# Norm gains as per-partition columns in the turned copies, a first weight tile in two transfers, and a first value product with four accumulators

## The chip, the cores and the metric

The kernel runs on all eight cores of one Trainium2 chip, one program, the same instructions on each. The number that counts is the device time in microseconds (us) of the slowest core. TensorE (PE) multiplies, ScalarE (ACT) and VectorE (DVE) copy and do elementwise work, GpSimd (POOL) has a few elementwise steps, and SyncE (SP) issues nearly all the DMAs from one queue, in the order in which they are written. Every engine runs its own instruction list in order; the lists meet at semaphores, placed by hand.

## The reference, cut to what matters

The layer is a hybrid decoder block on a sequence of 512 tokens with model width 1024:

```
h   = rmsnorm(x, norm_pre_mix)            # x * rsqrt(mean(x*x) + eps) * gain
p   = h @ w_in                            # split into xa, ga, q, fz, v, og, gate_a, gate_b
ya  = rg_lru(conv(xa)) * gelu(ga)
yb  = norm(hgrn2(q, fz, v)) * silu(og)
x   = x + rmsnorm((sigmoid(gate_a)*(ya@Wa) + sigmoid(gate_b)*(yb@Wb)) @ w_out)
x   = x + rmsnorm(conv_ffn(rmsnorm(x)))
```

Only the first line and the columns `v` of the second are touched. `rmsnorm` scales each token by a scalar of that token (`rs`) and each of the 1024 channels by a gain of that channel.

## The kernel before, in words

Each core owns 64 output tokens and computes its own window of the sequence: 512 tokens in four blocks of 128 (t = 0 to 3), with the tokens past the window at zero. The matrix products are done in three passes over rounded parts: an operand is split into a high part (`_hi`) and the rest (`_lo`), and hi x hi, lo x hi and hi x lo are accumulated in one PSUM bank. `v` is needed for all 512 tokens; `q`, `ga`, `og` and the gates only for the 66 tokens that a core owns or borders on.

**The opening.** For each block t, ACT takes the mean square of `x_in` and its inverse root (`x_rms`: lines 605, 607, 609). DVE multiplies the tokens by that scalar and by the gain (`h_scale`, line 930) into `h_tm`. The gain is a row of 1024 numbers; PE spreads it over the 128 partitions beforehand by a product with a row of ones into two PSUM banks (line 1239). PE turns the block into channel-major order with eight transposes (`turn`, line 1226) into two PSUM banks of four 128-column blocks each; ACT copies each bank as `h_hi` (`turn_hi`, line 614) and DVE takes the difference as `h_lo` (`turn_lo`, line 937).

**The value product v0.** Its weights come in two tiles of 1 MB (`v0a`: channels 0 to 511, `v0b`: 512 to 1023). The split of `v0a` is done by DVE (lines 947 and 877), that of `v0b` by ACT (`split_hi`, line 595) and DVE (`split_lo`, line 877). `v_product` (lines 1249, 1250, 1254) goes token block by token block over two PSUM banks (2 and 3) in turn: for a block t, four channel blocks of `v0a` with the high part of the weights (two products each), four with the low part, the turn of block t+1, and the same with `v0b`. A bank is used again when ACT has copied it out (`v_tile`, line 633).

**What follows.** PE goes on with `q` (`own_product`): own tokens into bank 2 (line 1265), then, after a wait, halo tokens into bank 3 (line 1275). Both waits are of the form `own_read >= READ[prior]`, and for `q` the priors are `("v0.2", "v0.3")`: the halo part starts after ACT has copied out the value block t = 3. Then come the heads, the first with tile `P0`. ACT's own order at this point is written out by hand:

```
v_tile(0, 2)
nc.scalar.preload_act_table_set(SET_SIG)
split_hi(TILE["P0"])
v_tile(0, 3)
```

`split_hi` waits for the transfer of its tile. The weights go through a ring of seven 1 MB buffers; the first seven tiles (`v0a`, `v0b`, four tiles of `q`, `P0`) and the four blocks of x have no buffer to wait for. SP issues them one after the other, with the gain, the parameters `pv`, the recurrent weights `lru_w` (1 MB) and the mask `valid` (256 KB, one row of 2 KB read for each partition) among them; `P0` is the last of them.

Of the kernel before, what the change touches and what calls it, by code (L numbers as in the profile page):

```python
# [152 lines left out]
def layer(nc, x, mask_in, wts, par, lru, gains, out):  # L153
    ctx = ExitStack()
    with ctx:
# [45 lines left out]
        zero_col = new("zero_col", [P, 1])  # L201
        ident = new("ident", [P, P])
# [80 lines left out]
        early, _ = over(off_xc)  # L283
        g_row = early("g_row", [1, D])
        ones_row = early("ones_row", [1, P])
# [24 lines left out]
        B_GAIN = 6  # L310
# [17 lines left out]
        g_spread = sem("g_spread")  # L328
# [131 lines left out]
        ALL_CONSTS = 11  # L460
# [4 lines left out]
        def _(sp):  # L465
# [66 lines left out]
        def _(pool):  # L532
# [6 lines left out]
            G.memset(ones_row[:, :], 1.0).then_inc(consts_made, 1)  # L539
# [13 lines left out]
            pool.wait_ge(g_spread, 1)  # L553
# [32 lines left out]
        def _(act):  # L586
# [33 lines left out]

            act.wait_ge(hi_ready, 1)
            split_hi(TILE["v0b"])
            turn_hi(1)
# [3 lines left out]
            def v_tile(g, t):  # L627

                if t < NT - 1:
                    act.wait_ge(part_done, (NT - 1) * g + t + 1)  # L630
                else:
                    act.wait_ge(tile_done, TILE[f"v{g}b"] + 1)
                A(v_tm[:, KT * g:KT * g + KT, t, :], bank[B_OWN + t % 2][:, :].rearrange("p (h c) -> p h c", c=P), ACT.Copy)\  # L633
                    .then_inc(own_read, 1)
# [74 lines left out]
            act.wait_ge(h_scaled, 2 * 2)  # L709
            v_tile(0, 0)  # L710
            turn_hi(2)
# [160 lines left out]
        def _(dve):  # L872
# [49 lines left out]
            def h_scale(t):  # L922
# [10 lines left out]
            def turn_lo(t, blocks=range(2)):  # L933
                for b in blocks:
                    dve.wait_ge(h_hi_ready, 2 * t + b + 1)
                    part = (slice(None), slice(4 * b, 4 * b + 4), slice(P * t, P * t + P))
                    V.tensor_tensor(h_lo[part], bank[B_TURN[t] + b][:, :].rearrange("p (a c) -> p a c", c=P),
                                    h_hi[part].bitcast(F32), ALU.subtract).then_inc(h_ready, 1)
# [18 lines left out]
            for b in range(2):  # L957
                V.tensor_copy(h_own[:, KT * b:KT * b + KT, :],
                              bank[B_TURN[NT - 1] + b][:, :].rearrange("p (a c) -> p a c", c=P)[:, :, LAST:P])\
                    .then_inc(h_own_ready, 1)  # L960
# [250 lines left out]
        def _(pe):  # L1211
# [25 lines left out]
            pe.wait_ge(g_pre_landed, 16)  # L1237
            for b in range(2):
# [447 lines left out]
```

## Time and profile before

| what | us |
|---|---|
| median of the runs shown (365.47 to 396.65) | 365.62 |
| the profiled execution | 364.75 |
| its span on the slowest core, number 6 | 363.0 |
| spans of the eight cores | 361.1 to 363.0 |

The profile is of one execution. Its span runs from the first to the last instruction of a core; the time of the execution is 1.75 us more. All times inside the kernel are counted from the start of a core's span, and they are those of core 6 where no core is named. The median lies 0.87 us above the profiled execution.

### The profile page before, as it was taken

How to read it: one execution, taken by the hardware profiler on the slowest of the kernel's cores; microseconds unless marked ns; L12 is line 12 of the kernel's file. 1: busy time of each engine (PE TensorE's matmuls, PEld its weight loads, DVE VectorE, ACT ScalarE, POOL GpSimd, SP SyncE). 2: the span in 40 equal slices, each digit the busy share in tenths (PEclk: the TensorE clock that was granted, in tenths of full speed). 3: DMA queues.
4: the chain of work that ended last, by engine and by line, in shares of the span. 5: the costliest groups of instructions: out<-in, count | busy, mean ns of one | idle time of the engine just before them, and what ended most of it. 6: DMA issues, size and time to landing. Idle time of an engine off the chain costs nothing.

```text
span 363.0 us, 7012 instructions; the slowest of 8 cores (361.1 to 363.0 us)
## 1 busy us (share of the span) xinstructions
PE 353.0 (97%) x2917; PEld 211.0 (58%) x2917; DVE 177.3 (49%) x372; ACT 148.4 (41%) x256; POOL 43.4 (12%) x79
## 2 busy tenths in 40 slices
PE   7899999999999999999999999999999999999993
PEld 3678457477685787886485766853433444345330
DVE  2774625306959476047437477564532254335601
ACT  3654521047474661275264563746011431323301
POOL 1001004006040230005014050301000000000000
PEclk9999999999999999999999999999999999999999
DMA  7999889393452605052691718979999999999981
GB/s 202 329 306 288 321 256 320 143 329 117 165 185 116 234 23 209 2 144 104 231 345 31 272 51 250 329 251 320 291 358 340 324 341 331 337 334 323 350 321 33
DMA packets 14056, 86.72 MB, mean 239 GB/s; under 512 B 1719, under 2 KB 2759, under 8 KB 4040
## 3 DMA queue, kind: packets, MB, share of 16 engines
q1 hardware_dynamic: 13474, 86.00, 70.9%
q8 instruction: 23, 0.38, 0.4%
q10 hardware_dynamic: 550, 0.27, 0.3%
q14 instruction: 9, 0.07, 0.1%
HBM read 85.73 MB, written 0.26 MB: 237 GB/s over the span
## 4 chain that ended last, share of the span: by engine, by line
PE 78%; DMA 16%; SPq 3%; ACT 1%; issue 0%; DVE 0%
PE bank L1265 23%; DMA w_raw<-weights_dram 16%; PE bank L1275 12%; PE bank L1343 9%; PE bank L1347 8%; PE bank L1344 8%; PE bank L1416 3%; PE bank L1249 2%; PE bank L1254 2%; PE bank L1250 2%; SPq L481 1%; PE bank L1393 1%; PE bank L1395 1%; PE bank L1394 1%; PE bank L1403 1%; PE bank L1355 1%
## 5 line engine op out<-in xcount | busy, mean ns | idle before, releaser
L1343 PE MATMUL bank<-h_hi,w_hi 128*128 128x512 f32 x128 | 52.0, 406 | 0.0
L1344 PE MATMUL bank<-h_lo,w_hi 128*128 128x512 f32 x128 | 50.4, 394 | 0.0
L1265 PE MATMUL bank<-w_raw,h_own 128*32 128x512 f32 x320 | 36.3, 594 | 0.0
L1265 PE MATMUL bank<-w_raw,g_f 128*32 128x512 f32 x320 | 36.3, 594 | 0.0
L877 DVE TENSOR_TENSOR w_lo<-w_raw,w_hi 128x2048 fp32r<-128x2048 f32 x12 | 27.4, 2286 | 15.0 <-ACT w_hi L595 14.9
L1347 PE MATMUL bank<-h_hi,w_lo 128*128 128x512 f32 x128 | 32.4, 395 | 0.0
L1343 PEld LDWEIGHTS bank<-h_hi,w_hi 128*128 128x128 f32 x128 | 24.1, 188 | 8.0 <-issue 2.9
L982 DVE TENSOR_SCALAR f_t<-k_t,hc 128x512 f32<-128x512 f32 x8 | 3.9, 486 | 50.1 <-ACT k_t L745 50.1
L568 POOL TENSOR_TENSOR k_t<-k_t,f_t 128x445 f32<-128x445 f32 x8 | 8.2, 1024 | 161.6 <-DVE f_t L987 161.6
L1347 PEld LDWEIGHTS bank<-h_hi,w_lo 128*128 128x128 f32 x128 | 24.1, 188 | 5.7
L1344 PEld LDWEIGHTS bank<-h_lo,w_hi 128*128 128x128 f32 x128 | 24.1, 189 | 5.0
L1249 PE MATMUL bank<-w_hi,h_hi 128*128 128x512 f32 x64 | 25.8, 403 | 1.1 <-ACT w_hi L595 0.7
L1007 DVE SCALAR_TENSOR_TENSOR xc<-bank,pv,xc 128x512 f32<-128x512 f32 (+3 forms) x32 | 23.9, 747 | 3.0 <-PE bank L1347 2.1
L1250 PE MATMUL bank<-w_hi,h_lo 128*128 128x512 f32 x64 | 25.2, 394 | 0.0
L595 ACT ACTIVATE w_hi<-w_raw 128x2048 fp32r<-128x2048 f32 x11 | 21.1, 1916 | 9.1 <-DMA w_raw<-weights_dram 4.4
L1174 DVE TENSOR_SCALAR u_c<-bank,pv 128x64 f32<-128x64 f32 x22 | 6.5, 336 | 33.0 <-ACT u_c L843 33.0
L1265 PEld LDWEIGHTS bank<-w_raw,h_own 128*32 128x32 f32 x320 | 9.7, 110 | 19.4 <-issue 18.5
L1265 PEld LDWEIGHTS bank<-w_raw,g_f 128*32 128x32 f32 x320 | 9.8, 110 | 18.8 <-issue 17.9
L1601 PE MATMUL bank<-w_raw,yf 128*64 128x512 f32 x88 | 19.7, 597 | 0.5 <-DMA w_raw<-weights_dram 0.5
L1275 PE MATMUL bank<-w_raw,h_own 128*32 128x256 f32 x320 | 19.3, 381 | 0.2 <-ACT v_tm L633 0.2
L1275 PE MATMUL bank<-w_raw,g_f 128*32 128x256 f32 x320 | 18.9, 379 | 0.0
L1254 PE MATMUL bank<-w_lo,h_hi 128*128 128x512 f32 x64 | 17.7, 399 | 0.3
(222 smaller groups left out, 532.8 us busy)
## 6 DMA issues: line engine op xcount, KB each, us to landing
w_raw<-weights_dram SPq DMA_DIRECT2D x77, 1024.0 KB, 13.9
x_in<-x_dram SPq DMA_DIRECT2D x4, 512.0 KB, 12.0
lru_w<-lru_w_dram SPq DMA_DIRECT2D x1, 1024.0 KB, 20.9
v_own<-v_tm ACTq DMA_DIRECT2D x2, 132.0 KB
valid<-there_dram SPq DMA_DIRECT2D x1, 256.0 KB, 23.2
x_own<-x_dram SPq DMA_DIRECT2D x2, 128.0 KB, 14.1
g_post<-gains_dram SPq DMA_DIRECT2D x2, 128.0 KB, 12.3
g_pref<-gains_dram SPq DMA_DIRECT2D x2, 128.0 KB, 10.6
```

What stands on the lines that cost most here:

```text
L595: A(w_hi[PART_SLOT[n]][:, :], w_raw[RAW_SLOT[n]][:, :], ACT.Copy).then_inc(hi_ready, 1)
L877: V.tensor_tensor(w_lo[PART_SLOT[n]][:, :], w_raw[RAW_SLOT[n]][:, :], w_hi[PART_SLOT[n]][:, :].bitcast(F32), ALU.subtract).then_inc(lo_rea ...
L1007: V.scalar_tensor_tensor(out=xc[j % 2][:, step:T], in0=bank[B_XA][:, 0:T - step], scalar=pcol(j, LRU_TAPS - 1 - step), in1=xc[j % 2][:, st ...
L1249: MM(psum, xh, part_of(w_hi, n, k), start=first, stop=False)
L1250: return MM(psum, xl, part_of(w_hi, n, k), start=False, stop=False)
L1254: return MM(psum, xh, part_of(w_lo, n, k), start=False, stop=last)
L1265: ins = MM(acc[Q * q:Q * q + Q, :], x[:, k0 + k, t:t + Q], w_raw[RAW_SLOT[tiles[q // 2]]][:, HALF * k:HALF * k + HALF], start=first and k ...
L1275: ins = MM(acc[Q * q:Q * q + Q, :], x[:, k0 + k, 0:Q], w_raw[RAW_SLOT[tiles[q // 2]]][:, c:c + QUART], start=first and k == 0, stop=last a ...
L1343: MM(psum, part_of(w_hi, k), h_hi[:, k, :], start=k == 0, stop=False)
L1344: MM(psum, part_of(w_hi, k), h_lo[:, k, :], start=False, stop=False)
L1347: ins = MM(psum, part_of(w_lo, k), h_hi[:, k, :], start=False, stop=k == KD - 1)
L1601: ins = MM(bank[2][OWN * b:OWN * b + OWN, :], yf[:, kb, :], w_raw[RAW_SLOT[n]][:, HALF * (2 * b + k):HALF * (2 * b + k) + HALF], start=kb ...
```

## The change

The gain is loaded as eight columns of 128 (`g_col`), one per channel block, instead of one row; the products that spread the row, and the waits on them, go. `h_scale` multiplies by the token scalar alone. The gain comes in where the turned block is copied out: ACT's copy is now one instruction per 128-column block with the column as its scale, and DVE's difference is one `scalar_tensor_tensor` per block (bank times column minus `h_hi`), where there was one instruction per four blocks. `h_own` is a product with the broadcast column instead of a copy.

The first weight tile comes in two transfers of 512 KB, with the second block of x between them, and DVE splits each half on its own (`first_split`). The value product v0 has a PSUM bank for each token block (2, 3, 6, 7), so that its order is free: the high products of the first two blocks go ahead of low ones, and the turns stand between them (`v0_product`). On ACT, `turn_hi(1)` goes ahead of the split of `v0b`, and `turn_hi(2)` ahead of `v_tile(0, 0)`. The second value product v1 keeps its order; the priors of `q` are as before.

```diff
-        B_GAIN = 6
+        B_V0 = [2, 3, 6, 7]
...
             window(0)
-            sp.dma_start(g_row[:, :], gains[G_PRE:G_PRE + 1, :]).then_inc(g_pre_landed, 16)
-            tile(LOAD[0])
+            sp.dma_start(g_col[:, :], pre_gain).then_inc(g_pre_landed, 16)
+            n = LOAD[0]
+            sp.dma_start(w_raw[RAW_SLOT[n]][:, 0:WT // 2], wts[n, :, 0:WT // 2]).then_inc(first_landed, 16)
             window(1)
+            sp.dma_start(w_raw[RAW_SLOT[n]][:, WT // 2:WT], wts[n, :, WT // 2:WT]).then_inc(w_landed[RAW_SLOT[n]], 16)
             tile(LOAD[1])
...
             def turn_hi(t):
-                for b in range(2):
-                    act.wait_ge(h_turned, 2 * t + b + 1)
-                    A(h_hi[:, 4 * b:4 * b + 4, P * t:P * t + P],
-                      bank[B_TURN[t] + b][:, :].rearrange("p (a c) -> p a c", c=P), ACT.Copy).then_inc(h_hi_ready, 1)
+                if t == 0:
+                    act.wait_ge(g_pre_landed, 16)
+                for k in range(KD):
+                    act.wait_ge(h_turned, 2 * t + k // KT + 1)
+                    c = P * (k % KT)
+                    A(h_hi[:, k, P * t:P * t + P], bank[B_TURN[t] + k // KT][:, c:c + P], ACT.Copy, scale=col(g_col, k))\
+                        .then_inc(h_hi_ready, 1)
             x_rms(0)
             turn_hi(0)
             x_rms(1)
-
+            turn_hi(1)
             act.wait_ge(hi_ready, 1)
             split_hi(TILE["v0b"])
-            turn_hi(1)
             x_rms(2)
             x_rms(3)
...
             act.wait_ge(h_scaled, 2 * 2)
+            turn_hi(2)
             v_tile(0, 0)
-            turn_hi(2)
             v_tile(0, 1)
             turn_hi(3)
...
-                    if t == 0:
-                        dve.wait_ge(g_spread, b + 1)
-                    V.scalar_tensor_tensor(out=h_tm[t % 2][:, c], in0=x_in[:, t, c], scalar=col(rs_c, t),
-                                           in1=bank[B_GAIN + b][:, :], op0=ALU.mult, op1=ALU.mult).then_inc(h_scaled, 1)
+                    V.tensor_scalar(h_tm[t % 2][:, c], x_in[:, t, c], col(rs_c, t), None, ALU.mult).then_inc(h_scaled, 1)
+
+            def turn_lo(t, blocks=range(KD)):
+                for k in blocks:
+                    dve.wait_ge(h_hi_ready, KD * t + k // KT * KT + KT)
...
+                    V.scalar_tensor_tensor(out=h_lo[part], in0=bank[B_TURN[t] + k // KT][:, c:c + P], scalar=col(g_col, k),
+                                           in1=h_hi[part].bitcast(F32), op0=ALU.mult, op1=ALU.subtract).then_inc(h_ready, 1)
+
+            def first_split(c, hi, lo, between=None):
+
+                V.tensor_scalar(w_hi[0][:, c], w_raw[RAW_SLOT[LOAD[0]]][:, c], 1.0, None, ALU.mult).then_inc(hi, 1)
+                if between:
+                    between()
+                dve.wait_ge(hi, 1)
+                V.tensor_tensor(w_lo[0][:, c], w_raw[RAW_SLOT[LOAD[0]]][:, c], w_hi[0][:, c].bitcast(F32), ALU.subtract)\
+                    .then_inc(lo, 1)
...
             h_scale(0)
-            turn_lo(0, [0])
-            dve.wait_ge(w_landed[RAW_SLOT[0]], 16)
-            V.tensor_scalar(w_hi[0][:, :], w_raw[RAW_SLOT[0]][:, :], 1.0, None, ALU.mult).then_inc(hi_ready, 1)
-            split_lo(TILE["v0a"])
-            turn_lo(0, [1])
+            dve.wait_ge(first_landed, 16)
+            dve.wait_ge(g_pre_landed, 16)
+            first_split(slice(0, WT // 2), first_hi, first_lo, between=lambda: turn_lo(0, range(KT)))
+            turn_lo(0, range(KT, KD))
             h_scale(1)
+            dve.wait_ge(w_landed[RAW_SLOT[LOAD[0]]], 16)
+            first_split(slice(WT // 2, WT), hi_ready, lo_ready)
+            turn_lo(1)
             split_lo(TILE["v0b"])
-            turn_lo(1)
             h_scale(2)
...
-            pe.wait_ge(g_pre_landed, 16)
-            for b in range(2):
-                MM(bank[B_GAIN + b][:, :], ones_row[:, :], g_row[:, HALF * b:HALF * b + HALF], start=True, stop=True)\
-                    .then_inc(g_spread, 1)
             turn(0)
-            keep_warm(5, 5)
+            keep_warm(5, 4)
...
+            def v0_product():
+
+                a, b = TILE["v0a"], TILE["v0b"]
+                early, late = range(0, KT // 2), range(KT // 2, KT)
+                pe.wait_ge(first_hi, 1)
+                v_hi(0, 0, 0, early)
+                pe.wait_ge(first_lo, 1)
+                v_lo(0, 0, 0, early)
+                hi_landed(a)
+                v_hi(0, 0, 0, late)
+                turn(1)
+                lo_landed(a)
+                v_lo(0, 0, 0, late)
+                v_hi(0, 1, 0)
+                v_lo(0, 1, 0)
+                hi_landed(b)
+                v_hi(0, 0, 1)
+                v_hi(0, 1, 1)
+                lo_landed(b)
+                v_lo(0, 0, 1)
+                turn(2)
+                v_lo(0, 1, 1)
+                v_hi(0, 2, 0)
+                v_hi(0, 2, 1)
+                turn(3)
+                v_lo(0, 2, 0)
...
```

`v_hi(g, t, b, blocks)` issues the two products with the high weights for each channel block, and for v0 waits for `h_ready` of that block; `v_lo` issues the one with the low weights.

## Rows read from the trace of the kernel before

**Rows 1.** Chain in order of time: start us, us, what; ahead of the halo of q.

```profile
11.51 28.96 DMA w_raw<-weights_dram
40.49 1.91 ACT w_hi L595
42.40 0.49 ACT v_tm L633
```

**Rows 2.** Timeline of core 6, 39 to 43 us: start, us, engine, line, idle before.

```profile
39.10 3.64 PE L1265 MATMUL bank<-w_raw,h_own 128*32 128x512 f32 x32
...
42.94 1.93 PE L1275 MATMUL bank<-w_raw,h_own 128*32 128x256 f32 x32 [0.20 <-ACT v_tm L633]
```

**Rows 3.** Timelines of core 7, then core 3: ACT's split of P0.

```profile
38.31 1.91 ACT L595 ACTIVATE w_hi<-w_raw 128x2048 fp32r<-128x2048 f32 x1 [1.27 <-DMA w_raw<-weights_dram]
...
40.36 1.91 ACT L595 ACTIVATE w_hi<-w_raw 128x2048 fp32r<-128x2048 f32 x1 [2.62 <-DMA w_raw<-weights_dram]
```

**Rows 4.** Spans and mean granted clock of these two cores.

```profile
core 3: 362.8 us, clock 0.996
...
core 7: 361.1 us, clock 0.995
```

**Rows 5.** Timeline of the opening, 4 to 17.3 us, core 6.

```profile
5.91 0.20 ACT L609 ACTIVATE rs_c<-rs_c 128x1 f32<-128x1 f32 x1
...
6.28 0.75 DVE L930 SCALAR_TENSOR_TENSOR h_tm<-x_in,rs_c,bank 128x512 f32<-128x512 f32 x1 [3.59 <-PE bank L1239]
...
7.79 0.71 PEld L1226 LDWEIGHTS bank<-ident,h_tm 128*128 128x128 f32 x4 [1.50 <-DVE h_tm L930]
...
8.95 0.60 ACT L614 ACTIVATE h_hi<-bank 128x512 fp32r<-128x512 f32 x1 [2.83 <-PE bank L1226]
9.40 1.77 PEld L1233 LDWEIGHTS bank<-ident 128*128 128x128 f32 x10
...
11.74 0.47 PE L1249 MATMUL bank<-w_hi,h_hi 128*128 128x512 f32 x1 [0.38 <-DVE w_hi L947]
11.81 1.06 ACT L605 ACTIVATE junk<-x_in 128x1024 f32<-128x1024 f32 x1 [1.36 <-DMA x_in<-x_dram]
...
17.22 0.47 PE L1249 MATMUL bank<-w_hi,h_hi 128*128 128x512 f32 x1 [0.68 <-ACT w_hi L595]
```

**Rows 6.** Two neighbouring products of v0, and the eight transposes of block 3.

```profile
20.50 0.40 PE L1249 MATMUL bank<-w_hi,h_hi 128*128 128x512 f32 x1
20.73 0.39 PE L1250 MATMUL bank<-w_hi,h_lo 128*128 128x512 f32 x1
...
29.51 1.02 PEld L1226 LDWEIGHTS bank<-ident,h_tm 128*128 128x128 f32 x8
```

**Rows 7.** Groups by line and shape: count, busy us, mean ns.

```profile
L853 ACT ACTIVATE u_halo<-bank,rs_c 128x128 f32<-128x128 f32 x1 | 0.4, 358 | 0.0
L1183 DVE SCALAR_TENSOR_TENSOR u_c<-bank,pv,u_c 128x64 f32<-128x64 f32 x88 | 17.8, 274 | 0.0
L1192 DVE TENSOR_TENSOR yf<-u_c 128x128 f32<-128x128 f32 x11 | 3.2, 287 | 1.3 <-ACT u_c L834 1.3
L877 DVE TENSOR_TENSOR w_lo<-w_raw,w_hi 128x2048 fp32r<-128x2048 f32 x12 | 27.4, 2286 | 15.0 <-ACT w_hi L595 14.9
L982 DVE TENSOR_SCALAR f_t<-k_t,hc 128x512 f32<-128x512 f32 x8 | 3.9, 486 | 50.1 <-ACT k_t L745 50.1
```

**Rows 8.** Timeline at 298 us, ACT: two copies with a column, one after the other.

```profile
297.88 0.69 ACT L852 ACTIVATE u_own<-bank,rs_c 128x512 f32<-128x512 f32 x1
298.46 0.47 ACT L853 ACTIVATE u_halo<-bank,rs_c 128x256 f32<-128x256 f32 x1
```

**Rows 9.** Stretches of core 6: busy us by engine, granted clock, DMA share, GB/s.

```profile
5.00:6.00 1.00, 1.00 (x3) 0.38 (x2) 0.00 (x0) 0.94 (x4) 0.00 (x0) 1.00 1.28 180
6.00:7.00 1.00, 1.00 (x3) 0.29 (x1) 0.72 (x1) 0.11 (x1) 0.00 (x0) 1.00 0.51 188
...
16.00:17.00 1.00, 0.54 (x4) 0.30 (x4) 0.00 (x0) 1.00 (x2) 0.00 (x0) 1.00 1.08 349
```

More of the change, by code:

```diff
@@ L149, with layer @@
 TURNS = ["q", "ga", "og"]
-def layer(nc, x, mask_in, wts, par, lru, gains, out):
+def layer(nc, x, mask_in, wts, par, lru, gains, pre_gain, out):
     ctx = ExitStack()
@@ L201, in layer @@
         zero_col = new("zero_col", [P, 1])
+        g_col = new("g_col", [P, KD])
         ident = new("ident", [P, P])
@@ L282, in layer @@
         lru_w = at("lru_w", [P, HEADS, 2, P], F32, off_l)
-        early, _ = over(off_xc)
-        g_row = early("g_row", [1, D])
-        ones_row = early("ones_row", [1, P])
+        early, _ = over(off_xc + 2 * T * 4)
         sp_t = early("sp_t", [P, 8, HEADS])
@@ L632, in v_tile @@
                     act.wait_ge(tile_done, TILE[f"v{g}b"] + 1)
-                A(v_tm[:, KT * g:KT * g + KT, t, :], bank[B_OWN + t % 2][:, :].rearrange("p (h c) -> p h c", c=P), ACT.Copy)\
+                psum = bank[B_OWN + t % 2] if g else bank[B_V0[t]]
+                A(v_tm[:, KT * g:KT * g + KT, t, :], psum[:, :].rearrange("p (h c) -> p h c", c=P), ACT.Copy)\
                     .then_inc(own_read, 1)
@@ new lines, in v_bank, with v_hi, v_lo @@
+            def v_bank(g, t):
+                return bank[B_OWN + t % 2 if g else B_V0[t]][:, :]
+            def v_hi(g, t, b, blocks=range(KT)):
+                n, toks = TILE[f"v{g}" + "ab"[b]], slice(P * t, P * t + P)
+                for k in blocks:
+                    kb = KT * b + k
+                    if g == 0:
+                        pe.wait_ge(h_ready, KD * t + kb + 1)
+                    over_hi(v_bank(g, t), n, h_hi[:, kb, toks], h_lo[:, kb, toks], k, kb == 0)
+            def v_lo(g, t, b, blocks=range(KT)):
+                n, toks = TILE[f"v{g}" + "ab"[b]], slice(P * t, P * t + P)
+                for k in blocks:
+                    kb = KT * b + k
+                    ins = over_lo(v_bank(g, t), n, h_hi[:, kb, toks], k, kb == KD - 1)
+                if t == NT - 1 and blocks[-1] == KT - 1:
+                    ins.then_inc(tile_done, 1)
+                elif b == 1:
+                    ins.then_inc(part_done, 1)
@@ new lines, in v0_product @@
+            def v0_product():
[23 more added lines that the diff above has]
+                v_lo(0, 2, 0)
+                v_lo(0, 2, 1)
+                v_hi(0, 3, 0)
+                v_hi(0, 3, 1)
+                v_lo(0, 3, 0)
+                v_lo(0, 3, 1)
@@ new lines, in v1_product @@
+            def v1_product(prior, between):
+                a, b = TILE["v1a"], TILE["v1b"]
+                for t in range(NT):
+                    pe.wait_ge(own_read, READ[f"v1.{t - 2}" if t >= 2 else prior[t]])
+                    if t == 0:
+                        hi_landed(a)
+                    v_hi(1, t, 0)
+                    if t == 0:
+                        lo_landed(a)
+                    v_lo(1, t, 0)
+                    if t == 0:
+                        hi_landed(b)
+                    v_hi(1, t, 1)
+                    if t == 0:
+                        lo_landed(b)
+                    v_lo(1, t, 1)
+                    if t == 1:
+                        between()
@@ L1454, in _ @@
                     if f == "v1":
-                        v_product(1, ("ogT0", "ogT1"), after=lambda: attend(j))
+                        v1_product(("ogT0", "ogT1"), between=lambda: attend(j))
                     else:
@@ L1675 @@
         maps.append({"x": window, "there": there, **shared})
-    maps = [{f"{n}_dram": np.ascontiguousarray(m[n]) for n in ("x", "there", "weights", "params", "lru_w", "gains")}
+    maps = [{f"{n}_dram": np.ascontiguousarray(m[n]) for n in ("x", "there", "weights", "params", "lru_w", "gains", "pre_gain")}
             for m in maps]
```

56 lines of the change are left out of this document (13 added, 43 removed).

## The prediction, on record before the change was run

> **What bounds the kernel now.** I read the chain of work that ended last, in order of time, before anything else, because the change touches only the first 40 us and PE has next to no idle time after them. The chain does not pass through the work that is changed. It runs along SP's issues, then through one transfer that lands 28.96 us after its issue, then through ACT's high part of that tile, ACT's copy of a value block [rows 1], and PE's halo product of q at 42.94 [rows 2]. The tile is P0, the last of the ring's first seven: ACT has it in its list ahead of the copy of value block 3, and PE's halo part of q is written to wait for that copy.
>
> Next the timeline around that place. PE leaves v0 at 39.10, works through the own part of q, and then stands 0.20 us until ACT's copy is done [rows 2]. So on core 6 the end of v0 and the landing of P0 meet there almost together, and P0 is the later one: an earlier end of v0 would by itself only lengthen that wait. Last the other cores. P0 lands late on some and early on others, and the spans follow it: on core 3 the split starts at 40.36, on core 7 at 38.31 [rows 3], and their spans are 362.8 and 361.1 [rows 4]. The metric is the slowest core, and the slowest ones are those on which P0 is late. What the change does to the front is therefore worth what it does to the later of two times: the end of v0 plus the own part of q, and P0's landing plus 2.45 us (1.91 for the split, 0.5 for the copy and the hand-over, 40.49 to 42.94 [rows 1, 2]).
>
> **The change part by part: the end of v0.** I follow core 6 through the opening and sum in its own time.
>
> The gain products go. DVE waited 3.59 us for them before its first h_scale at 6.28; the token scalar is there at 6.11 [rows 5]. Scaling alone is a tensor_scalar of 512 columns, 0.49 at most [rows 7] for each half, so the first four transposes start at about 6.7 instead of 7.79: 1.1 earlier. They take 1.16 until ACT can start (7.79 to 8.95 [rows 5]), so ACT starts at 7.86.
>
> ACT's copies become eight of 128 columns with a column as scale. The nearest row is one 128-column copy from PSUM with a column: 358 ns [rows 7]. Its two bounds: 0.36 when nothing overlaps, and 0.25 if each starts 0.11 ahead of the end of the one before, as two such copies do (0.69 from 297.88, the next at 298.46 [rows 8]). I take 0.26, near the second, since these copies follow each other too: 2.1 us a block, where two of 0.60 were 1.1. The block's high part is ready at about 9.95.
>
> DVE's differences become eight of 128 columns. The rows at hand are 64 columns in a row (17.8 us for 88, 0.20 each) and a lone 128 (287 ns) [rows 7]; 0.27 lies between, 2.15 us a block, where two of 0.69 were 1.3. DVE's order is then: half of v0a high (0.7, when its 512 KB are there: 1.0 of the 2.1 MB that have landed by 11.81 [rows 5], so near 7, an estimate, with 1 us to spare), four differences from 8.95, half of the low part (half of 2.29 [rows 7]) until 11.25, four more differences until 12.35, h_scale(1) until 13.3, second half high until 14.0, low until 15.2. The second half of v0a and block 1 of x are together the same bytes as before, there by 11.81 [rows 5], so DVE does not wait for them. ACT's norm of block 1 (a square of 1.06 and short steps) ends near 11.7, ahead of DVE.
>
> PE: turn, four warm-ups (eight products at 0.18 to 0.21, where ten loads took 1.77 [rows 5]) and then v0 at 10.2 instead of 11.74. A product is 0.233 after the last (20.50, 20.73), a turn 0.85 to 1.02 [rows 6]. Four products to 11.15; the half low part holds the next two until 11.25, they end at 11.75; then PE stands until the second half's high part at 14.0. This 2.3 us stall is new: turn(1) is queued behind that wait, and ACT and DVE wait for turn(1). Four products to 15.0, turn(1) to 15.85, two low ones. ACT copies block 1 from 15.65 (four done at 16.7), DVE has its first difference at 17.0, and PE starts on block 1 of tokens there, with 12 of its 96 products done. Before, at 17.22 it had also done 12 [rows 5]. The early start has thus been spent on a stall of its own, and the order behind it decides: from 17.0 PE has 84 products (19.6) and two turns (1.8), with a wait of some 0.3 for the first difference of block 2, since ACT now has more to do ahead of it. The sum is 38.6, against 39.10: 0.5 us earlier. That ACT splits v0b only after turn(1), until 19.65, costs nothing while PE has block 1's high and low products with v0a (2.8 us) in front of it; without that cover it would be 2 us. With 0.36 and 0.29 for the small copies, a block takes 0.8 and 0.2 more on ACT and DVE, and the three of them that PE meets give at most 1.5: 40.1. With 0.20 for both, and the second half split right after it lands, the stall is 2.3 shorter at most: 36.5. I take 38.6 and keep 36.5 to 40.1.
>
> **P0's landing.** The same bytes stand ahead of it in the queue, so its time moves only by what smaller transfers cost. g_col is 128 rows of 32 bytes where there was one row of 4 KB, and v0a has rows of 4 KB instead of 8. The nearest row on one side: the stretch that holds pv, a small transfer of 128 short rows, moved 349 GB/s [rows 9], no less than its neighbours; that says 0. On the other side: the two stretches with the gain's row in flight moved 180 and 188 [rows 9]; against the 349 that is 0.33 MB in two us, or 0.95 us. I take 0, from the row that is nearer in kind, and keep 0 to 0.95; a gain is excluded, since no byte leaves the queue ahead of P0.
>
> The Trainium skill, "DMA: Bandwidth & Descriptors", speaks against this part: its specifications want at least 512 bytes a row and say that shorter ones are read, modified and written, and its rules for kernel authors want 1 MiB or more a transfer, with about 2 us fixed for each. Taken in full for the one transfer that is added, P0 would land 2 us later and the time would be 367.6. The stretches above, in which several small transfers are queued together and the engines stay busy, do not bear out such a fixed price.
>
> **The sum.** On the late cores the halo of q starts at the later of 38.6 + 3.64 = 42.24 and 40.49 + 2.45 = 42.94. The second holds, as before: 0.0 us, with PE's new wait there 0.7 instead of 0.20. On the early cores it is up to 0.5, which the metric does not see. Everything behind is in PE's order and unchanged; v1's products come in the same order. So the profiled execution would stay at 364.75, and the median, 0.87 above it, at 365.6.
>
> **The rivals.** *The gain comes through*: v0 ends at its early bound and P0 is early on every core, as it is on core 7. With P0 at 38.31 the halo could start at 40.76 as far as ACT goes; PE would be there at 40.14 by the early bound and at 42.24 by the sum. The slow cores would gain 2.2 or 0.7, and the time is 363.4 to 364.9. For it: half the cores have P0 early. Against: the other half do not, and the change moves no byte of theirs.
>
> *The clock* (slower): the rows show that PE's opening runs near the lower level: ten warm-up loads 0.18 apart, eight transposes later 0.13 [rows 5, 6], while the first products of v0 are at the full 2.4 GHz, after four microseconds without a rest. The change takes out the long gain products and puts a 2.3 us stall after six products. If PE is then at 1.2 GHz, the six products and turn(1) behind it take 2.2 more until the first difference of block 1, and the next eight 1.9: v0 ends at 40.8 to 42.7, halo 44.4 to 46.3, the time 367.1 to 369.0. It decides from v0's end at 39.3 on. The Trainium skill, "TensorE: Matmul & The Clock Gate", says under "What's actually happening" that the clock is halved for an engine that was not busy lately; the granted clock in the stretches is 1.00 [rows 9] in the opening too, so the trace decides neither way.
>
> *P0 lands later*: 0.2 to 0.95 at the price above: 365.8 to 366.6. *It doesn't do what it says*: the first products start no earlier than 11.74, since ACT's eight copies and DVE's order hold them; then v0 ends near 40.1 and the time is 366.5.
>
> **How the numbers follow.** No change, 365.2 to 365.8: 0.45. P0 later: 0.15. Not what it says: 0.10. Clock: 0.12. Gain comes through: 0.18. The range 364.2 to 367.6 leaves out the lower part of the gain (0.08) and most of the clock (0.10). A change of 2% (7.3 us) is about what a measurement of this kernel can tell from no change; no case reaches it, so 0.02 faster, 0.95 same, 0.03 slower.
>
> **What would show it.** Right: first transposes at 6.7, v0's first product near 10.2, a PE stall of some 2 us before the second half's high part, q's own part near 38.6, and a wait of PE for v_tm, ACT behind P0's transfer, on the slowest cores. Wrong: q's own part after 39.5, products of v0 0.43 apart, or P0 landing at a quite different time on the slowest core.

## The result: slower by one per cent, and the profile after

The changed kernel takes 368.72 us in the median of six runs (368.28 to 370.3), the kernel before 365.19 in the runs beside them: a ratio of 1.010, 95% interval 1.0079 to 1.012. The forecast was 365.6, no change, with a range up to 367.6. The loss is 3.5 us. (A ratio, here and below, is over executions in which neither die was held at a lower clock than the other; on one of the chips, B, there were none.) The profiled execution of the changed kernel is 368.6 with a span of 366.8.

I read the spans first, against the two cores of [rows 4].

```profile
core 0: 366.8 us, clock 0.996
...
core 3: 364.4 us, clock 0.994
...
core 7: 363.8 us, clock 0.996
```

Every core is longer, core 3 by 1.6 and core 7 by 2.7; the slowest is now core 0. Next its chain in order of time (start us, us, what), which answers to [rows 1]:

```profile
1.69 8.50 DMA w_raw<-weights_dram
10.21 0.69 DVE w_hi L944
10.91 1.03 DVE h_lo L939 x4
11.94 1.13 DVE w_lo L948
13.07 1.04 DVE h_lo L939 x4
14.11 0.86 DVE h_tm L932 x2
14.97 0.61 DVE w_hi L944
15.62 0.80 PE bank L1259
...
20.17 0.50 PE bank L1259
```

The chain has moved into the work that was changed. Before, it came to PE's halo of q from the landing of P0; now it begins with the first half of the first weight tile, which lands at 10.2, runs down DVE's list without a gap, and goes over to PE at the second half. The timeline of core 0 shows the steps that the sum was made of, to be set beside [rows 5] and [rows 6]:

```profile
6.80 1.97 PE L1240 MATMUL bank<-ident,h_tm 128*128 128x128 f32 x8 [2.94 <-DVE h_tm L932]
...
8.02 2.17 ACT L618 ACTIVATE h_hi<-bank,g_col 128x128 fp32r<-128x128 f32 x8 [1.79 <-PE bank L1240]
...
10.21 0.69 DVE L944 TENSOR_SCALAR w_hi<-w_raw 128x1024 fp32r<-128x1024 f32 x1 [3.07 <-DMA w_raw<-weights_dram]
...
11.31 0.77 PE L1259 MATMUL bank<-w_hi,h_hi 128*128 128x512 f32 x1 [0.83 <-DVE h_lo L939]
11.88 0.63 PE L1260 MATMUL bank<-w_hi,h_lo 128*128 128x512 f32 x1
12.30 0.63 PE L1259 MATMUL bank<-w_hi,h_hi 128*128 128x512 f32 x1
...
12.34 1.06 ACT L606 ACTIVATE junk<-x_in 128x1024 f32<-128x1024 f32 x1 [2.15 <-DMA x_in<-x_dram]
...
14.09 0.88 DVE L932 TENSOR_SCALAR h_tm<-x_in,rs_c 128x512 f32<-128x512 f32 x2
...
15.62 0.80 PE L1259 MATMUL bank<-w_hi,h_hi 128*128 128x512 f32 x1 [1.27 <-DVE w_hi L944]
16.21 0.63 PE L1260 MATMUL bank<-w_hi,h_lo 128*128 128x512 f32 x1
16.64 0.63 PE L1259 MATMUL bank<-w_hi,h_hi 128*128 128x512 f32 x1
...
17.49 1.75 PE L1240 MATMUL bank<-ident,h_tm 128*128 128x128 f32 x8
...
20.17 0.50 PE L1259 MATMUL bank<-w_hi,h_hi 128*128 128x512 f32 x1 [0.46 <-DVE h_lo L939]
...
42.29 3.64 PE L1275 MATMUL bank<-w_raw,h_own 128*32 128x512 f32 x32
45.75 1.91 PE L1285 MATMUL bank<-w_raw,h_own 128*32 128x256 f32 x32
```

Three things stand out. DVE stands 3.07 us for the first half and ACT 2.15 us for block 1 of x. The products from 11.88 and from 16.21 start 0.42 and 0.43 apart, where neighbours in [rows 6] were 0.23 apart. And q's own part starts at 42.29, its halo at 45.75 without a wait, where [rows 2] had 39.10 and 42.94. ACT's split of P0, which answers to [rows 3], starts on core 0 at 43.25 behind ACT's own table load; P0 has long been there.

Why the first half came late is seen in the stretches of core 6 (busy us by engine, granted clock, DMA share, GB/s), the core of [rows 9]:

```profile
5.00:6.00 1.00, 0.00 (x0) 0.00 (x0) 0.00 (x0) 0.94 (x4) 0.00 (x0) 1.00 0.72 82
6.00:7.00 1.00, 0.34 (x2) 0.34 (x3) 0.88 (x2) 0.09 (x1) 0.00 (x0) 1.00 0.66 98
10.00:12.00 2.00, 0.75 (x3) 0.49 (x3) 1.51 (x5) 0.05 (x1) 0.00 (x0) 1.00 1.02 416
```

The stretches from 5 to 7 moved 82 and 98 GB/s, where [rows 9] had 180 and 188 in the same two stretches, and then 416. The same bytes are in by 14 us, to within 2%, but the first half and block 1 of x, which the opening waits for, are among the slow ones. In the kernel before, the whole first tile was there 8.7 us after its issue at 1.61 on core 6, at 10.3, and at 9.0 to 10.3 on all cores; here the half of it lands at 10.2 on core 0 and at 9.3 to 10.5 on all.

Of the 3.8 us by which the slowest span grew (363.0 on core 6 before, 366.8), 2.8 are there at the halo of q (42.94 to 45.75). The waits of PE on core 0 name the next piece (us in total, times, longest): a late weight tile near the end of the program cost 1.1, where core 6 before lost 0.5 to such a tile. The remaining 0.4 I can't place.

```profile
PE bank L1259 <- DVE h_lo L939: 1.6, 3, 0.8
PE bank L1259 <- DVE w_hi L944: 1.3, 1, 1.3
PE bank L1653 <- DMA w_raw<-weights_dram: 1.1, 1, 1.1
```

### The profile page after: what moved, and what is told of

It reads as the page before. It is cut to its first block, busy times and chain, and to the rows that moved or that the text cites. A ratio compares the mean times of both kernels' runs of the same rounds, so it can differ in the third digit from the quotient of the medians.

```text
span 366.8 us, 7046 instructions; the slowest of 8 cores (363.8 to 366.8 us)
## 1 busy us (share of the span) xinstructions
PE 352.2 (96%) x2911; PEld 211.9 (58%) x2911; DVE 179.3 (49%) x398; ACT 152.7 (42%) x280; POOL 43.3 (12%) x78
## 4 chain that ended last, share of the span: by engine, by line
PE 85%; DMA 11%; DVE 2%; ACT 1%; SPq 0%; issue 0%; ACTq 0%
PE bank L1275 24%; PE bank L1285 12%; DMA w_raw<-weights_dram 11%; PE bank L1395 9%; PE bank L1399 8%; PE bank L1396 8%; PE bank L1259 4%; PE bank L1260 4%; PE bank L1264 4%; PE bank L1468 3%; PE bank L1445 1%; PE bank L1447 1%; PE bank L1446 1%; PE bank L1455 1%; PE bank L1407 1%; DVE h_lo L939 1%
## 5 line engine op out<-in xcount | busy, mean ns | idle before, releaser
L881 DVE TENSOR_TENSOR w_lo<-w_raw,w_hi 128x2048 fp32r<-128x2048 f32 x11 | 25.0, 2284 | 11.6 <-ACT w_hi L596 11.6
L1259 PE MATMUL bank<-w_hi,h_hi 128*128 128x512 f32 x64 | 26.9, 420 | 2.9 <-DVE h_lo L939 1.6
L1260 PE MATMUL bank<-w_hi,h_lo 128*128 128x512 f32 x64 | 26.2, 410 | 0.0
L1275 PEld LDWEIGHTS bank<-w_raw,h_own 128*32 128x32 f32 x320 | 9.7, 110 | 19.4 <-issue 18.5
L1653 PE MATMUL bank<-w_raw,yf 128*64 128x512 f32 x88 | 19.5, 595 | 1.1 <-DMA w_raw<-weights_dram 1.1
## 6 DMA issues: line engine op xcount, KB each, us to landing
x_in<-x_dram SPq DMA_DIRECT2D x4, 512.0 KB, 11.6
```

The costliest lines, as they stand in the source:

```text
L881: V.tensor_tensor(w_lo[PART_SLOT[n]][:, :], w_raw[RAW_SLOT[n]][:, :], w_hi[PART_SLOT[n]][:, :].bitcast(F32), ALU.subtract).then_inc(lo_rea ...
L1259: MM(psum, xh, part_of(w_hi, n, k), start=first, stop=False)
L1260: return MM(psum, xl, part_of(w_hi, n, k), start=False, stop=False)
L1275: ins = MM(acc[Q * q:Q * q + Q, :], x[:, k0 + k, t:t + Q], w_raw[RAW_SLOT[tiles[q // 2]]][:, HALF * k:HALF * k + HALF], start=first and k ...
L1653: ins = MM(bank[2][OWN * b:OWN * b + OWN, :], yf[:, kb, :], w_raw[RAW_SLOT[n]][:, HALF * (2 * b + k):HALF * (2 * b + k) + HALF], start=kb ...
```

## The experiments

The explanation to be tested: the first tile's halves are read as 4 KB out of every 8 KB of a row, and that is slow; the opening waits for it. The rivals: the column of 128 rows of 32 bytes is what is slow; the clock at 1.2 GHz around the new stall; DVE's order, with the second half queued behind block 1's scaling.

The table gives for each kernel the mean over the eight cores, from their timelines, of four starts: DVE's split of the first half, DVE's scaling of block 1, PE's first product of block 1, and q's own part. One profile each. The kernels ran on different chips (median of the kernel before on each: A 365.19, B 383.78, C 365.33, D 381.18, E 383.01), so a ratio is only to be set beside those of its own chip; of the kernels on chip B only the openings are read. The changed kernel profiled twice (first row and e13) differs by 0.6 us in the first column and 0.7 in the last: that is how much a mean of one profile is worth. Its ratio on chip E, 1.0066, also lies below the 1.008 to 1.012 that was expected of it there, so a comparison across chips is worth no more than that.

| kernel | chip | first half | scaling of block 1 | product of block 1 | q's own part | ratio, 95% interval |
|---|---|---|---|---|---|---|
| before | A | | | | 38.78 | 1 |
| changed | A | 9.84 | 13.72 | 19.14 | 41.31 | 1.010 [1.0079, 1.012] |
| e1 no column | B | 8.88 | 13.04 | 18.28 | 40.10 | |
| e2 one transfer | B | 10.03 | 13.84 | 19.13 | 41.27 | |
| e3 before + column | B | | | | 39.30 | |
| e4 warm-ups | B | 9.38 | 13.41 | 18.20 | 40.34 | |
| e5 contiguous halves | C | 8.28 | 12.82 | 17.76 | 39.88 | 1.0045 [1.003, 1.006] |
| e6 e5 + warm-ups | C | 8.21 | 12.78 | 17.60 | 39.73 | 1.0034 [1.0019, 1.005] |
| e7 e6 + factors as rows, DVE's order | C | 8.30 | 13.42 | 16.91 | 39.04 | 1.0011 [0.9994, 1.0029] |
| e8 e7 + q's banks free early | C | 7.95 | 13.31 | 17.00 | 39.13 | 1.0001 [0.999, 1.0012] |
| e9 one transfer | D | 10.24 | 14.13 | 19.73 | 41.86 | 1.0048 [1.0018, 1.0077] |
| e10 no column | D | 9.09 | 13.08 | 18.28 | 40.09 | 1.0009 [0.9984, 1.0034] |
| e11 warm-ups | D | 9.52 | 13.51 | 18.32 | 40.45 | 1.0041 [1.0017, 1.0066] |
| e12 e6 + DVE's order | D | 8.60 | 13.79 | 17.49 | 39.63 | 1.0034 [1.0006, 1.0061] |
| e13 changed, again | E | 9.28 | 13.40 | 18.44 | 40.57 | 1.0066 [1.0041, 1.0091] |
| e14 factors as rows | E | 9.44 | 13.38 | 18.60 | 40.75 | 1.0055 [1.0037, 1.0073] |
| e15 e8 with one transfer | E | 9.81 | 14.23 | 17.81 | 39.94 | 1.0021 [1.0002, 1.0039] |
| e16 contiguous + rows | E | 8.17 | 12.96 | 18.03 | 40.17 | 1.0021 [1.0001, 1.0041] |

**The halves' layout.** e5 keeps everything and stores the two halves of the first tile one behind the other.

```diff
-sp.dma_start(w_raw[RAW_SLOT[n]][:, 0:WT // 2], wts[n, :, 0:WT // 2])
+sp.dma_start(w_raw[RAW_SLOT[n]][:, 0:WT // 2], halves_of(n)[0])   # contiguous 512 KB
```

> The changed kernel with the two halves of v0a laid out one after the other in memory, so that each transfer of 512 KB reads one run and not 4 KB out of every 8 KB; the same 128 rows of 4 KB on the chip's side. Theory pitch (reading every second 4 KB is what ran at 66 to 250 GB/s from 4 to 9 us, since the same bytes in one transfer ran at 180 to 350): rates of 4 to 9 us at 200 to 300, the first half's split starts near 7.5 to 8.5 instead of 9.3 to 10.5, x of block 1 lands about 1 us earlier, q's own part starts 1 to 2 us earlier, time 1 to 2 us below the changed kernel (ratio to the kernel before about 1.005). Theory size (transfers of 512 KB or rows of 4 KB are slow as such): rates and landing as in the changed kernel, ratio 1.01.

Measured: the same stretches of core 6, now of e5.

```profile
5.00:6.00 1.00, 0.00 (x0) 0.00 (x0) 0.00 (x0) 0.89 (x1) 0.00 (x0) 1.00 0.79 156
6.00:7.00 1.00, 0.00 (x0) 0.00 (x0) 0.15 (x1) 0.75 (x4) 0.00 (x0) 1.00 1.05 311
10.00:12.00 2.00, 2.00 (x9) 1.81 (x8) 2.00 (x6) 1.97 (x7) 0.00 (x0) 1.00 1.03 317
```

311 GB/s from 6 to 7 where the changed kernel had 98, and no catching up later. Against the two profiles of the changed kernel the first half is split 1.6 and 1.0 us earlier in the mean, q's own part starts 1.4 and 0.7 earlier, and the ratio is 1.0045. Rows of the same 4 KB, from other addresses: the layout is a cause. All the profiles bear it out. In the mean of the eight cores, the seven with the halves as the change has them (changed, e1, e4, e10, e11, e13, e14) moved 128 to 179 GB/s from 6 to 7 and 343 to 424 from 10 to 12; the eleven others, with contiguous halves or one transfer, moved 196 to 302 and 314 to 340.

e2, and e9 as the same kernel on chip D, go back to one transfer of 8 KB rows ahead of block 1 of x.

```diff
-sp.dma_start(w_raw[..][:, 0:WT // 2], ...); window(1); sp.dma_start(w_raw[..][:, WT // 2:WT], ...)
+tile(n); window(1)
```

> The changed kernel with v0a in one transfer of 1 MB ahead of block 1 of x; everything else, the split by halves too, as it is. Theory halves: rates of 4 to 9 us come back to 200 to 300, v0a lands by 10.2 as before the change, the second half's high part is no longer late and the time is 366 to 367. Theory column: the rates stay low, v0a whole lands near 12, the first product is later than now by 1 to 2 and the time is 369 to 370.5. Theory clock: first products later, still 0.43 apart, 368.7 or more.

> The changed kernel with the first weight tile in one transfer of 8 KB rows ahead of block 1 of x, for a ratio beside the kernel before. If splitting the transfer gains nothing because its 4 KB rows are read slowly: the whole tile lands at 9.4 to 10.5, DVE's second half is never late, q's own part starts at 40.1 to 41.5 and the ratio is 1.006 to 1.010, no higher than the changed kernel's 1.010. If the halves were worth their place: the ratio is above 1.012.

Measured: the whole tile is there when the changed kernel's half is (split at 10.03 and 10.24 in the mean, 9.84 and 9.28 there), and the rates of core 6 in e2 are 156, 262 and 324 in the three stretches (82, 98 and 416 in the changed kernel). Asking for half the tile thus bought 0.2 to 1.0 us at the split, since the half came at less than half the rate from 5 to 7 us. e9's ratio, 1.0048, is below the 1.006 expected and below those of the changed kernel on two other chips, so there is no sign that the halving as built is a gain; that it is a loss is not shown.

**The column.** e1, and e10 as the same kernel on chip D, drop the column from the opening; they leave the factors out of the result.

```diff
-sp.dma_start(g_col[:, :], pre_gain).then_inc(g_pre_landed, 16)
+G.memset(g_col[:, :], 1.0).then_inc(consts_made, 1)      # pre_gain is loaded later, into a spare tile
```

> The changed kernel with the gain column set to 1 by a memset, and its load of 128 rows of 32 bytes moved to the middle of the kernel into a tile that nobody reads; so the gain of the first norm is left out of the result. Theory column (the 128 short rows hold up the transfers behind them: the changed kernel moves 66 to 250 GB/s from 4 to 9 us where the kernel before moved 205 to 311): the first half of v0a lands 2 us or more earlier, 8 us or before instead of 10.2, the rates of 4 to 9 us are back at 200 to 300, q's own part starts 1.5 to 3 us earlier than 42.3 and the time is 366 to 367. Theory halves (the rows of 4 KB of the halved tile are what is slow): landing and rates as in the changed kernel, time 368.7. Theory clock (TensorE at 1.2 GHz in its first products is the cost by itself): time down by less than 1, products still 0.43 apart.

> The changed kernel with the column of the norm's factors set to one and its load of 128 rows of 32 bytes moved to the middle of the program; it leaves out the factors of the first norm. If the column is a small part and the halves of the first tile the larger: the first half is split at 8.5 to 9.6 and the ratio is 1.006 to 1.009. If the column is what makes the opening late: the first half is split before 8 and the ratio is 1.003 or less.

Measured: the first half is split at 8.88 and 9.09 in the mean, q's own part at 40.1 both times, 0.5 and 1.2 ahead of the two profiles of the changed kernel. Core 6 of e1 still has 86 and 119 GB/s from 5 to 7 and 440 from 10 to 12: the slow reading does not need the column. e10's ratio of 1.0009 speaks for the column as most of the loss, its opening against it; why its time is shorter than its opening says is not shown.

e14 keeps the factors but loads them as 8 rows of 512 bytes, which PE and DVE turn into the column.

```diff
-sp.dma_start(g_col[:, :], pre_gain)                       # 128 rows of 32 bytes
+sp.dma_start(g_rows[:, :], pre_gain)                      # 8 rows of 512 bytes
+nc.tensor.transpose(bank[7][:, 0:KD], g_rows[:, :], ident[0:KD, 0:KD])    # PE, ahead of turn(0)
+V.tensor_copy(g_col[:, :], bank[7][:, 0:KD])              # DVE
```

> The changed kernel with the norm's factors loaded as 8 rows of 512 bytes and turned into the column by one product of PE and one copy of DVE; the halves of the first tile, the warm-ups ahead of v0 and DVE's order as in the changed kernel, four more warm-ups ahead of the first turn. If the column of 32-byte rows is about half of the loss: the first half is split at 8.5 to 9.5, q's own part is at 40.1 in the mean of the cores, ratio 1.004 to 1.007. If it is nearly nothing beside the halves: q's own part at 41 or later, ratio 1.008 or more.

Measured: 9.44, 40.75 and 1.0055. The split and the ratio lie where the column was to be half of the loss, but the changed kernel has 9.28, 40.57 and 1.0066 on the same chip, so nothing clear of the noise is gained. Core 6 moves 57 and 156 GB/s in the two early stretches and 440 in the late one. e3 goes the other way and adds the column, unused, to the kernel before.

```diff
 sp.dma_start(g_row[:, :], gains[G_PRE:G_PRE + 1, :]).then_inc(g_pre_landed, 16)
+sp.dma_start(g_col[:, :], pre_gain).then_inc(col_landed, 16)
```

> The kernel before, with the column's load (128 rows of 32 bytes) added behind the gain's row, into a tile that nobody reads; nothing else changed. Theory column: the rates of 4 to 9 us fall to 70 to 250, v0a lands 1 to 2.5 us later than before, v0 and q's own part start later by that much and P0 lands later too; the time is 366.5 to 368. Theories halves and clock: no change from the kernel before, within 0.5.

Measured: 58, 82 and 41 GB/s from 4 to 5 us on cores 0, 5 and 7 (205 to 287 on all cores of the kernel before), and q's own part 0.5 later (39.30, 38.78). The openings together put the column at up to half a microsecond, at the edge of what these profiles tell; only e10's ratio says more.

e16 mends both reads and nothing else, but for four more warm-up products ahead of the first turn, which e14 has too.

> The changed kernel with both reads mended (factors as 8 rows, contiguous halves) and nothing else. If the two add up: q's own part at 38.7 in the mean of the cores, against 41.3 of the changed kernel, ratio about 1.001. If they are the same lost time seen twice, or the clock and the order hold the rest: 39.4 to 39.9, ratio 1.002 to 1.004.

Measured: 1.0021 on the chip on which the changed kernel has 1.0066 and e14 1.0055. Some two thirds of the loss go with the two reads by the middles of the intervals, which are 0.2% wide to each side, and e14, which differs from e16 in the layout alone, says that the layout is most of that. q's own part is at 40.17 in the mean, later than either branch had it; core 5, whose block 0 of x came at 6.56 and not at 4.1 to 5.1, has 42.40, and the other seven lie between 38.9 and 41.0. On cores 5 and 7 PE also ran at half its clock for a while, which is the next cause.

**The clock.** e4, and e11 as the same kernel on chip D, only add warm-up products.

```diff
 turn(0)
-keep_warm(5, 4)
+keep_warm(5, 6)
 ...
 v_lo(0, 0, 0, early)
+keep_warm(5, 6)
 hi_landed(a)
```

> The changed kernel with warm-up products added in PE's two stalls: two more ahead of v0, six after the first two low products. Theory clock: the products after the stall come 0.23 apart, the first product of block 1 comes 1 to 2 us earlier, time 366.8 to 367.8. Theories column and halves: products may come faster, but DVE has h_scale(1) at 14.1 and the second half's high part at 14.9 as now, so that at most 1 us is gained on cores where they were slow: 367.8 to 368.7.

> The changed kernel with two more warm-up products ahead of v0 and six in PE's stall before the second half of the first tile, nothing else. If the clock at 1.2 GHz is a part of the loss: products behind the stall stand 0.23 apart on all cores, q's own part starts at 39.9 to 40.8 and the ratio is 1.005 to 1.008. If the products that stood 0.43 apart were only hidden beside the wait for the differences of block 1: the ratio stays at 1.009 to 1.011.

Measured: the products behind the stall, on core 0 of e4.

```profile
12.82 1.50 PE L1247 MATMUL bank<-ident 128*128 128x128 f32 x12
14.68 0.50 PE L1259 MATMUL bank<-w_hi,h_hi 128*128 128x512 f32 x1 [0.36 <-DVE w_hi L944]
15.02 0.40 PE L1260 MATMUL bank<-w_hi,h_lo 128*128 128x512 f32 x1
15.26 0.39 PE L1259 MATMUL bank<-w_hi,h_hi 128*128 128x512 f32 x1
...
15.72 1.03 PE L1240 MATMUL bank<-ident,h_tm 128*128 128x128 f32 x8
...
17.94 0.50 PE L1259 MATMUL bank<-w_hi,h_hi 128*128 128x512 f32 x1 [0.71 <-DVE h_lo L939]
```

0.23 to 0.24 apart, and the turn takes 1.03 where the changed kernel's core 0 took 1.75. The time from DVE's scaling of block 1 to PE's first product of it tells the price, since only the second half's split, four products, the turn and one copy and one difference lie in it: 4.78 to 4.81 on all eight cores of e4. In the changed kernel it is 4.78 to 4.80 on cores 4, 6 and 7, 5.24 on core 1, and 5.78 to 6.09 on cores 0, 2, 3 and 5, whose products behind the stall are up to 0.43 apart. The granted clock, the third number from the end, says why on core 2; core 0 stands below it.

```profile
16.00:17.00 1.00, 1.00 (x3) 0.64 (x3) 0.35 (x1) 0.00 (x0) 0.00 (x0) 0.50 0.97 293
...
16.00:17.00 1.00, 1.00 (x3) 0.79 (x3) 0.83 (x1) 0.00 (x0) 0.00 (x0) 1.00 1.12 362
```

On cores 1, 2, 3 and 5 it falls to 0.50, between 12.7 and 15.9 us, and is back at 18.5 to 19.5. On core 0 it reads 1.00, but its products are 0.43 apart all the same, ahead of the stall too; there the spacing shows the level and the column does not. So PE ran at the lower of its two levels, 1.2 GHz, and it cost 1.0 to 1.3 us on four cores, the slowest among them, and 0.5 on core 1.

The column falls to 0.50 in the opening of each of the nine kernels that have the stall and no warm-ups in it, on one to four cores (two in e13, one in e5), and on no core of the seven with warm-ups there (e4, e6, e7, e8, e11, e12, e15). The length of the stall does not decide it: core 4 of the changed kernel stood 2.04 us and kept its clock, cores 3 and 5 stood 1.70 and lost it. The Trainium skill, "TensorE: Matmul & The Clock Gate", "What's actually happening", has an engine that was not busy lately at half its clock; the trace agrees on the cores that fell and in the warm-ups' effect, while cores 4, 6 and 7 kept 0.23 behind the same rest.

e11's ratio on chip D is 1.0041, below the 1.005 to 1.008 expected, with the time from scaling to product at 4.78 to 4.94 on all cores; how much of the loss that is can't be said without the changed kernel on that chip.

e6 puts the same warm-ups on e5.

> The kernel of the run above with two more warm-up products ahead of v0 and six in PE's stall after the first two low products. Theory clock beside pitch: products after the stall 0.23 apart on every core, the first product of block 1 near 17.2 as the sum on record had it (17.0), q's own part near 38.8, ratio to the kernel before 0.998 to 1.003. If the clock costs nothing: as the run above.

Measured: 1.0034 against 1.0045, intervals that overlap; q's own part 0.15 earlier in the mean, but 0.8 on core 2 (40.97, 40.20), the one core of e5 with products 0.43 apart behind the stall.

**DVE's order and P0.** e12 lets DVE split the second half ahead of the second four differences and of block 1's scaling; e7 adds the factors as rows.

```diff
-turn_lo(0, range(KT, KD)); h_scale(1)
 dve.wait_ge(w_landed[RAW_SLOT[LOAD[0]]], 16)
-first_split(slice(WT // 2, WT), hi_ready, lo_ready)
+first_split(slice(WT // 2, WT), hi_ready, lo_ready, between=rest_and_next)   # turn_lo, h_scale(1) in between
```

> The changed kernel with contiguous halves and warm-ups (1.0034 before) and, on DVE, the second half's high part taken ahead of the second four differences and of block 1's scaling; the column stays as 128 rows of 32 bytes. If the order on DVE makes the rest of the loss: products behind the stall at 13.4 to 14.2, q's own part at 38.7 to 39.5 and a ratio of 0.999 to 1.002. If it was the column that the kernel with both edits got rid of: the ratio stays at 1.003.

> The run above, and: the gain comes as eight rows of 512 bytes that PE turns into columns (one transpose, one copy by DVE) instead of 128 rows of 32 bytes; and DVE takes the high part of the second half ahead of the second four differences and h_scale(1). Theory column: the transfers behind the gain land 0.5 to 1 us earlier. Theory order: PE's stall ahead of the second half's products shrinks from 2 us to under 1, turn(1) comes 1 us earlier; together q's own part starts near 37. Floor by P0 (the claim of the prediction): the time does not follow, since the halo of q still waits for the copy of value block 3 behind P0's split: PE waits 1 to 2 us there on the cores where P0 is late, ratio 0.995 to 1.0. If there is no floor: ratio 0.992 to 0.996.

Measured: the second half is split at 12.15 in e12 instead of 13.57 in e6, but block 1's scaling is 1.0 later for it, and q's own part moves by 0.1. So the order gains nothing in the opening: DVE's list is full either way. e12's 1.0034 has no gain over e6's, but they ran on different chips, and on cores 1, 2, 4 and 6 of e12 PE also waits 0.8 to 1.7 us for the value block at q's halo, so the ratio by itself does not tell what the order is worth. e7, which also has the four warm-ups of e14, brings q's own part to 39.04, nearly that of the kernel before, and there the old floor shows. Core 6 of e7, ACT and then PE around the halo of q:

```profile
42.22 1.91 ACT L602 ACTIVATE w_hi<-w_raw 128x2048 fp32r<-128x2048 f32 x1 [2.50 <-DMA w_raw<-weights_dram]
44.03 0.58 ACT L643 ACTIVATE v_tm<-bank 128x512 f32<-128x512 f32 x1
...
38.77 3.64 PE L1287 MATMUL bank<-w_raw,h_own 128*32 128x512 f32 x32
44.67 0.64 PE L1297 MATMUL bank<-w_raw,h_own 128*32 128x256 f32 x8 [2.26 <-ACT v_tm L643]
```

PE stands 2.26 us until the value block is copied, ACT behind P0: the floor at P0's landing plus 2.45 (42.22 + 2.45 = 44.67). Three cores of e7 wait so, and they are its three longest (364.2, 364.2 and 364.5, the others 363.5 and less). e8 takes the wait away: with four accumulators q needs only the banks of value blocks 0 and 1.

```diff
-own_product("q", "a", ("v0.2", "v0.3"))
+own_product("q", "a", ("v0.0", "v0.1"))
```

> The run above with the waits of q for the value blocks 0 and 1, whose banks it takes, instead of 2 and 3. Floor by P0: PE goes from the own part of q to the halo part with no wait, the time falls by 0.7 to 2 us against the run above, ratio 0.990 to 0.996. No floor: the same as the run above within 0.3 us.

Measured: core 1, on which P0 lands late.

```profile
40.76 1.92 ACT L602 ACTIVATE w_hi<-w_raw 128x2048 fp32r<-128x2048 f32 x1 [1.04 <-DMA w_raw<-weights_dram]
42.58 0.57 ACT L643 ACTIVATE v_tm<-bank 128x512 f32<-128x512 f32 x1
...
38.77 3.64 PE L1287 MATMUL bank<-w_raw,h_own 128*32 128x512 f32 x32
42.23 1.91 PE L1297 MATMUL bank<-w_raw,h_own 128*32 128x256 f32 x32
```

The halo starts at 42.23 with no wait, ahead of the copy. No core of e8 waits there, and the longest span is 363.5 instead of 364.5. The fall of 0.7 to 2 us that was expected did not come: the medians are 365.65 for e7 and 365.54 for e8, and the intervals overlap, so that the floor costs time is seen in the spans of one profile each and not in the runs. Both times are that of the kernel before: what the changed kernel lost is given back, and nothing is gained, as q's own part still starts no earlier than 38.78.

e15 is e8 with the first tile in one transfer.

> The kernel that came out level with the one before (factors as 8 rows, warm-ups, DVE's order, q's accumulators free early), but with the first tile in one transfer instead of two contiguous halves. If halving buys nothing even where its rows are contiguous: q's own part within 0.5 us of that kernel's 39.1 in the mean of the cores, ratio 0.999 to 1.002. If the contiguous halves are what pays for the rest: q's own part at 40 or later, ratio 1.003 or more.

Measured: 39.94 and 1.0021, on the border of both expectations. Contiguous halves may be worth up to 0.8 us in the opening; it is not settled.

## Why the prediction was wrong

All three signs that it named for being wrong are there: q's own part after 39.5 (42.29), products 0.43 apart, and P0 at another time on the slowest core (42.18 on core 0, as read below).

**What held.** The gain products' wait went: the first transposes start at 6.80 (sum 6.7), ACT's copies take 2.17 us a block (2.1), DVE's differences 2.16 (2.15). The new stall of PE before the second half is there. The early start is spent on it: with the opening mended, q's own part is at 39.0 to 39.1 (e7, e8), the kernel before has 38.78 and the sum had 38.6 (its terms add up to 38.7). And PE does wait until P0's landing plus 2.45 when it comes early (e7), and no longer when the prior is changed (e8).

**The step that failed** is the landing of the first half, "near 7, an estimate, with 1 us to spare", together with the second half and block 1 of x, said to be there by 11.81 as before, "so DVE does not wait for them". The estimate took the rate of whole 8 KB rows for halves of them. The half came at 10.21 on core 0, 9.3 to 10.5 on all cores, and block 1 of x at 12.34. Even laid out contiguously the half is split at 8.28 in the mean of the cores (e5), so the estimate was too early by more than its 1 us to spare before the layout came into it. I had a row for the price of small rows in P0's term and used none for the transfer that stands first in the queue. The sum also needed more of block 1 of x than it said: for ACT's norm to end near 11.7 its data had to be there at 10.0, as the norm takes 1.7, and all that was worked out was 11.81. With the data at 11.81 the scaling could not have started before 13.5, where the sum had 12.35.

By the sum's own terms, core 0 is 3.7 us late at q's own part (42.29 against 38.6). 1.74 of it is there at DVE's scaling of block 1 (14.09, sum 12.35): the transfers, as DVE runs from the first half's landing to this point without a gap and block 1's norm ends there too. 1.43 is added until PE's first product of block 1 (6.08, sum 4.65), and 1.3 of that is the clock, by the 4.78 of the cores that kept theirs. 0.52 is added from there to the end of v0 (22.12, sum 21.6): the wait for block 2's first difference, put at 0.3, is 0.55 (the four products from 28.53 at 0.233 each end at 29.46, the next starts at 30.02), and the first product behind a wait takes some 0.1 more than 0.233, twice.

**The rivals.** *The clock* named a time of 367.1 to 369.0 and v0's end at 40.8 to 42.7, and the measured 368.6 and 42.29 lie inside. That is luck: its mechanism is real, but its price was 2.2 to 4.1 and it carries 1.3 of the 3.7, on half the cores. The late transfers, which no rival named, carry more. Core 6 lost nothing to the clock and still has a span of 366.0, so of the 3.8 by which the slowest span grew at most 0.8 hang on it. *P0 lands later* came true beyond its bounds of 0 to 0.95: on core 0 P0 lands 29.0 us after its issue at 13.2, at 42.18, where the latest before was 40.47 [rows 1], and the mean of the cores is 39.97 against 38.83. It did not decide the time, since PE comes to the halo only at 45.75. But by the floor the halo could not have started before 44.6 on core 0 even if v0 had ended at 38.6. In e13 the mean is 39.3 and the latest 41.5, so the size of it is not settled. *Doesn't do what it says* asked for first products no earlier than 11.74; they begin at 10.7 to 11.6, later than the sum's 10.2, and held by DVE's data. *The gain comes through* did not happen in any kernel.

"Everything behind is in PE's order and unchanged" missed the 1.1 us that core 0 waits for a weight tile near the end; cores 2, 4 and 6 wait 0.8 to 1.1 as well.

## What to carry to other kernels

Before you split a transfer to have its first part early, ask how its rows lie in memory: a part of each row is not the same read as a part of the tile, and a half at less than half the rate lands hardly earlier than the whole. An opening that hands PE a few products and then a stall can pay twice, once for the stall and, on some cores, once more for the clock behind it; warm-up products in the stall kept the clock on every core here. And before speeding up what leads to a point, look for the second thing that the point waits for: here, with the opening repaired, PE stood up to 2.26 us at q's halo until q was given its banks early.

## What the runs showed of the hardware that was not expected

Reading 4 KB out of every 8 KB moved 57 to 156 GB/s in the microseconds from 5 to 7 on core 6 (changed kernel, e13, e14), and 408 to 440 followed from 10 to 12, more than the 299 to 360 of the kernel before on any core. Read contiguously, the same transfers moved 311 and 324 from 6 to 7 (e5, e16). It is not the same on all cores: in e13, cores 2 and 4 moved 291 from 6 to 7, and q's own part on core 2 began at 39.28. What distinguishes them was not tried, nor why the layout matters.
